# Spectral sums and products of a long convolution moved from GpSimd to VectorE, with the transforms in another order

## The edit

The transforms are ordered turns, taps, then for each block of frequencies the signal's and the filter's spectra. The sums, the differences and all four products are VectorE's, placed behind steps 8 and 10 to 14; nothing of them stands behind step 15 any more. GpSimd's functions for them are gone. The odd halves of the spectra lie in other buffers.

```diff
--- before.py
+++ after.py
@@ -475,9 +475,8 @@
 
 
         uses1 = [("turn", j) for j in range(4)]
-        uses1 += [("u", part, f, odd) for part in range(2) for f in range(2) for odd in range(2)]
         uses1 += [("tap", t, half) for t in range(4) for half in range(2)]
-        uses1 += [("k", part, f, odd) for f in range(2) for part in range(2) for odd in range(2)]
+        uses1 += [(of, part, f, odd) for f in range(2) for of in "uk" for part in range(2) for odd in range(2)]
 
 
         HY_AHEAD = 6
@@ -494,11 +493,13 @@
                 at += 1
         assert at >= len(uses1)
 
-        odd_parts = {("u", part, f): big[:, 28 + f, :] for part in range(2) for f in range(2)}
-        odd_parts.update({("k", part, f): ring_f[:, 0, 2 * f + part] for part in range(2) for f in range(2)})
-
-
-        BEHIND = {12: [("product", 0, 1)], 15: [("product", 1, 1), ("times", 0), ("times", 1)]}
+        odd_parts = {("u", part, f): k_spec[part][2 * f] for part in range(2) for f in range(2)}
+        odd_parts.update({("k", part, 0): k_spec[part][3] for part in range(2)})
+        odd_parts.update({("k", part, 1): ring_f[:, 0, part] for part in range(2)})
+
+
+        BEHIND = {8: [("mirrored", 0)], 10: [("sums", 0), ("product", 0, 0)], 11: [("mirrored", 1), ("product", 0, 1)],
+                  12: [("sums", 1), ("times", 0)], 13: [("product", 1, 0)], 14: [("product", 1, 1), ("times", 1)]}
         NARROW = 2
         head_root = gain[:, 0:4]
 
@@ -669,29 +670,6 @@
             me.e = eng
             g = nc.gpsimd
 
-            def filter_sums(part, f):
-
-                eng.wait_ge(S("fill_read").sem, fill_at["k", part, f, 1])
-                plus, minus = (k_spec[part][2 * f + i] for i in range(2))
-                odd = odd_parts["k", part, f]
-                me.count(g.tensor_tensor(plus, minus, odd, ALU.add).then_inc(me.done.sem, 1), me.done)
-                eng.wait_ge(*me.own())
-                me.count(g.tensor_tensor(minus, minus, odd, ALU.subtract).then_inc(S("filter_sums").sem, 1), S("filter_sums"))
-                eng.wait_ge(*me.own())
-
-            def product(f, mirror):
-
-                i = 2 * f + mirror
-                ur, us, kr, ks = u_spec[0][:, i, :], u_spec[1][:, i, :], k_spec[0][i], k_spec[1][i]
-                ss, sr = ring_f[:, 0, 0], ring_f[:, 0, 1]
-                for to, x, y in ((ss, us, ks), (sr, us, kr), (us, ur, ks), (ur, ur, kr)):
-                    me.count(g.tensor_tensor(to, x, y, ALU.mult).then_inc(me.done.sem, 1), me.done)
-                    eng.wait_ge(*me.own())
-                me.count(g.tensor_tensor(us, us, sr, ALU.add).then_inc(me.done.sem, 1), me.done)
-                eng.wait_ge(*me.own())
-                me.count(g.tensor_tensor(ur, ur, ss, ALU.subtract).then_inc(S("first_products").sem, 1), S("first_products"))
-                eng.wait_ge(*me.own())
-
             def pad_queries(hd):
 
                 if hd < 2:
@@ -726,26 +704,10 @@
                             place_of_n, loaded, _ = ada_place(n)
                             eng.dma_start(place_of_n, a["ada%d" % layer][m - LATE_AT if layer == 0 else m]).then_inc(loaded.sem, 16)
 
-            def mirrored(part, f):
-
-                eng.wait_ge(S("fill_read").sem, fill_at["u", part, f, 1])
-                plus, minus = (u_spec[part][:, 2 * f + i, :] for i in range(2))
-                odd = odd_parts["u", part, f]
-                me.count(g.tensor_tensor(plus, minus, odd, ALU.add).then_inc(me.done.sem, 1), me.done)
-                eng.wait_ge(*me.own())
-                me.count(g.tensor_tensor(minus, minus, odd, ALU.subtract).then_inc(S("mirrored").sem, 1), S("mirrored"))
-                eng.wait_ge(*me.own())
-
             load_columns(mixed)
             for hd in range(1, HEADS1):
                 pad_queries(hd)
-            for part in range(2):
-                for f in range(2):
-                    mirrored(part, f)
-            for f in range(2):
-                for part in range(2):
-                    filter_sums(part, f)
-                product(f, 0)
+
             def lru_inputs(l):
 
                 for t in range(KD):
@@ -1651,14 +1613,12 @@
                 of, part, f, odd = use
 
                 if odd:
-                    if of == "u" and part:
-                        eng.wait_ge(S("mirrored").sem, f + 1)
                     dst = odd_parts[of, part, f]
                 elif of == "u":
                     dst = u_spec[part][:, 2 * f + 1, :]
                 else:
-                    if (part, f) == (0, 0):
-                        eng.wait_ge(S("mirrored").sem, 4)
+                    if f:
+                        eng.wait_ge(S("filter_sums").sem, 2)
                     dst = k_spec[part][2 * f + 1]
                 act(dst, B(7), ACT.Copy).then_inc(S("fill_read").sem, 1)
                 eng.wait_ge(S("fill_read").sem, fill_at[use])
@@ -1700,7 +1660,7 @@
                     fill(use)
                 if hd and q == 1:
                     oroot1(hd - 1)
-            eng.wait_ge(S("first_products").sem, 2)
+            eng.wait_ge(S("filter_sums").sem, 4)
             split_hi(mixed[4].slot0)
             osq1(HEADS1 - 1)
             oroot1(HEADS1 - 1)
@@ -2477,10 +2437,30 @@
                     me.count(v.tensor_tensor(taps_diff[:, t, :], sq[:, 1, :], t1[:], ALU.subtract).then_inc(S("taps_used").sem, 1), S("taps_used"))
                     eng.wait_ge(*me.own())
 
+            def mirrored(f):
+
+                for part in range(2):
+                    eng.wait_ge(S("fill_read").sem, fill_at["u", part, f, 1])
+                    plus, minus = (u_spec[part][:, 2 * f + i, :] for i in range(2))
+                    odd = odd_parts["u", part, f]
+                    me.count(v.tensor_tensor(plus, minus, odd, ALU.add).then_inc(me.done.sem, 1), me.done)
+                    eng.wait_ge(*me.own())
+                    me.count(v.tensor_tensor(minus, minus, odd, ALU.subtract).then_inc(me.done.sem, 1), me.done)
+                    eng.wait_ge(*me.own())
+
+            def filter_sums(f):
+
+                for part in range(2):
+                    eng.wait_ge(S("fill_read").sem, fill_at["k", part, f, 1])
+                    plus, minus = (k_spec[part][2 * f + i] for i in range(2))
+                    odd = odd_parts["k", part, f]
+                    me.count(v.tensor_tensor(plus, minus, odd, ALU.add).then_inc(me.done.sem, 1), me.done)
+                    eng.wait_ge(*me.own())
+                    me.count(v.tensor_tensor(minus, minus, odd, ALU.subtract).then_inc(S("filter_sums").sem, 1), S("filter_sums"))
+                    eng.wait_ge(*me.own())
+
             def product(f, mirror):
 
-                eng.wait_ge(S("mirrored").sem, 4)
-                eng.wait_ge(S("filter_sums").sem, 2 * f + 2)
                 i = 2 * f + mirror
                 ur, us, kr, ks = u_spec[0][:, i, :], u_spec[1][:, i, :], k_spec[0][i], k_spec[1][i]
                 me.count(v.tensor_tensor(t1[:], us, ks, ALU.mult).then_inc(me.done.sem, 1), me.done)
@@ -2496,7 +2476,6 @@
 
             def times(f):
 
-                eng.wait_ge(S("first_products").sem, f + 1)
                 for part in range(2):
                     plus, minus = u_spec[part][:, 2 * f, :], u_spec[part][:, 2 * f + 1, :]
                     me.count(v.tensor_tensor(k_spec[part][2 * f], plus, minus, ALU.add).then_inc(me.done.sem, 1), me.done)
@@ -2544,7 +2523,11 @@
                 for use in plan[n][2]:
                     fill(use)
                 for what in BEHIND.get(n, ()):
-                    if what[0] == "product":
+                    if what[0] == "mirrored":
+                        mirrored(what[1])
+                    elif what[0] == "sums":
+                        filter_sums(what[1])
+                    elif what[0] == "product":
                         product(what[1], what[2])
                     else:
                         times(what[1])
```

## The computation

```python
def _long_conv(u, k2, bias):
    l = u.shape[1]
    uf = u.astype(jnp.float32)
    U = jnp.fft.rfft(uf, n=2 * l, axis=1)
    K = jnp.fft.rfft(k2, axis=0)
    y = jnp.fft.irfft(U * K[None], n=2 * l, axis=1)[:, :l]
    return (y + uf * bias.astype(jnp.float32)).astype(u.dtype)

def _hyena(p, conv_w, conv_b, filt, bias):
    p = _short_conv3(p, conv_w, conv_b)
    x0, x1, v = jnp.split(p, 3, axis=-1)
    return x0 * _long_conv(v * x1, filt, bias)
...
w = p[:, :, 0] - lam * p[:, :, 1]          # p: two softmaxes of each head
return jnp.einsum("bhqk,bkhd->bqhd", w.astype(v.dtype), v)
```

## Where the time went without the edit

| | before |
|---|---|
| median of three executions | 2501.95 us (2499.27 to 2502.16) |
| span of the profiled execution, first to last instruction | 2495.9 us |
| TensorE busy | 2433.6 us, 98% |
| VectorE busy | 1708.5 us, 68% |
| ScalarE busy | 991.9 us, 40% |
| GpSimd busy | 164.0 us, 7% |
| mean granted clock of TensorE, share of full speed | 0.997 |
| chain that ended last, by engine | PE 80%, DVE 11%, ACT 3%, issue 3%, DMA 2% |

### Its profile

How to read it: one execution, slowest core, us unless ns; L and a number is a source line. 1 busy time by engine, 2 the same in 40 slices (tenths; PEclk the granted TensorE clock), 3 DMA queues, 4 the chain that set the end, 5 groups by cost and what they waited for, 6 DMA issues and landing times.

```text
span 2495.9 us, 28198 instructions
## 1 busy us (share of the span) xinstructions
PE 2433.6 (98%) x11057; PEld 1952.2 (78%) x11057; DVE 1708.5 (68%) x2247; ACT 991.9 (40%) x1332; POOL 164.0 (7%) x236
## 2 busy tenths in 40 slices
PE   7999899999999999999999999999999999999998
PEld 4876368888888888888778788888877787888887
DVE  7985687865658955668987785554699876733334
ACT  4244334522423522333855443122348554421221
POOL 0100240000000000000000000000001000000000
PEclk9999999999999999999999999999999999999999
DMA  8431003555552454553211235554532112223222
GB/s 331 174 115 59 17 30 119 191 182 202 177 208 82 161 182 164 173 174 125 91 62 56 79 107 163 175 185 150 178 120 78 53 47 85 101 78 117 87 89 86
DMA packets 67291, 315.42 MB, mean 126 GB/s; under 512 B 7223, under 2 KB 14775, under 8 KB 45144
## 3 DMA queue, kind: packets, MB, share of 16 engines
q1 hardware_dynamic: 41816, 221.34, 25.6%
q0 software_dynamic: 25344, 92.29, 11.5%
HBM read 311.50 MB, written 2.10 MB: 126 GB/s over the span
## 4 chain that ended last, share of the span: by engine, by line
PE 80%; DVE 11%; ACT 3%; issue 3%; DMA 2%; SPq 0%; POOL 0%; DVEq 0%; ACTq 0%
PE psum L780 22%; PE psum L782 22%; PE psum L781 22%; PE psum L1286 3%; PE psum L1011 2%; PE psum L1271 1%; DVE w_lo L2081 1%; DMA big<-in_ada_first 1%; PE psum L1067 1%; PE psum L1157 1%; PE psum L954 1%; DMA w_raw<-in_w 1%; PE psum L1342 1%; ACT w_hi L1468 1%; DVE cols L2404 1%
## 5 line engine op out<-in xcount | busy, mean ns | idle before, releaser
L2081 DVE TENSOR_TENSOR w_lo<-w_raw,w_hi 128x2048 fp32r<-128x2048 f32 (+1 forms) x192 | 419.0, 2183 | 320.7 <-ACT w_hi L1468 318.2
L780 PE MATMUL psum<-x_hi,w_hi 128*128 128x512 f32 x1568 | 617.0, 393 | 7.4 <-DVE w_lo L2081 5.3
L782 PE MATMUL psum<-x_hi,w_lo 128*128 128x512 f32 x1568 | 610.3, 389 | 0.0
L781 PE MATMUL psum<-x_lo,w_hi 128*128 128x512 f32 x1568 | 610.1, 389 | 0.0
L1468 ACT ACTIVATE w_hi<-w_raw 128x2048 fp32r<-128x2048 f32 (+1 forms) x192 | 350.5, 1825 | 490.2 <-DMA w_raw<-in_w 489.5
L781 PE MATMUL psum<-hidden_lo,w_hi 128*128 128x512 f32 (+1 forms) x971 | 375.4, 387 | 0.0
L780 PEld LDWEIGHTS psum<-x_hi,w_hi 128*128 128x128 f32 x1568 | 294.4, 188 | 73.4 <-DVE w_lo L2081 8.9
L780 PE MATMUL psum<-hidden_hi,w_hi 128*128 128x512 f32 (+1 forms) x907 | 351.2, 387 | 0.0
L782 PE MATMUL psum<-hidden_hi,w_lo 128*128 128x512 f32 (+1 forms) x907 | 350.5, 386 | 0.0
L781 PEld LDWEIGHTS psum<-x_lo,w_hi 128*128 128x128 f32 x1568 | 294.4, 188 | 63.6 <-issue 3.1
L782 PEld LDWEIGHTS psum<-x_hi,w_lo 128*128 128x128 f32 x1568 | 294.3, 188 | 61.3
(11 more groups left out here) (496 smaller groups left out, 3440.8 us busy)
## 6 DMA issues: line engine op xcount, KB each, us to landing
w_raw<-in_w SPq DMA_DIRECT2D x160, 1024.0 KB, 4.9
ada_w<-in_ada POOLq DMA_DIRECT2D x158, 512.0 KB, 3.9
w_raw<-in_w SPq DMA_DIRECT2D x32, 704.0 KB, 4.0
big<-in_ada POOLq DMA_DIRECT2D x18, 512.0 KB, 5.4
big<-in_ada_first SPq DMA_DIRECT2D x8, 1024.0 KB, 13.0
extra<-in_w_uq SPq DMA_DIRECT2D x8, 384.0 KB, 3.2
residual<-in_xT SPq DMA_DIRECT2D x2, 1024.0 KB, 6.8
cond_row<-in_c_row SPq DMA_DIRECT2D x4, 512.0 KB, 4.7
```

The source lines that it names most:

```text
L780: mm(o, w_h, x_h, start=first, stop=False)
L781: mm(o, w_h, x_l, start=False, stop=False)
L782: return mm(o, w_l, x_h, start=False, stop=last)
L2081: v.tensor_tensor(wl[:, r, 0:n], raw[:, r, 0:n], wh[:, r, 0:n].bitcast(f32), ALU.subtract).then_inc(w_split.sem, 1)
```

## On the chip

Run time went up by 1.4%.

| | before | after |
|---|---|---|
| median | 2501.51 us (2499.27 to 2502.16, 4 executions) | 2536.1 us (2535.36 to 2539.14, 4 executions) |
| ratio to before | | 1.014, 95% interval 1.0126 to 1.0154 |
| span of the profiled execution | 2495.9 us | 2537.3 us |
| mean granted clock of TensorE | 0.997 | 0.985 |
| VectorE busy | 1708.5 us | 1717.6 us |

A forecast was written before the change was run, and what follows sets the result against it. VectorE's in-order attention steps were taken to bound the kernel. The last combinations' 26.5 us plus 23.5 us of added work made 50 against 42.4, 7.6 us later, other parts about zero: 2508.5 us, range 2498 to 2515.

The forecast's parts named there:

- The path from VectorE to TensorE: Attention steps: VectorE runs maxima, combination, then work put behind it, in order; TensorE's transposes wait for each combination.
- the order's price: Blocks before the last combinations: filter taps turn faster than spectra in TensorE's queue but wait for VectorE; roughly cancels.
- the end: Behind the last combination: VectorE's work shrinks from 9.1 to 6.6 us, returning nothing, since TensorE has its own 11.1 us.
- The blocks before: Blocks ahead of the last five combinations: gains and losses of the new order of taps and spectra should roughly cancel.
- The last combinations: From the reciprocal after combination 11 to the end of combination 15: 42.4 us become 50, ending 7.6 us later.
- The count of VectorE's operations: Sums, products and halves behind combinations 11 to 14: 7.0, 7.0, 5.4 and 4.1 us, together 23.5 us.
- the sum: Last combinations: 42.4 us without an 8.1 us product, about 5 us GpSimd lengthening, some 3 us waits leaves 26.5; plus 23.5 is 50.
- The relief from GpSimd: Last combinations on VectorE: without GpSimd's sums and products the other operations lose about 5 us of lengthening.

## Review

### Why the prediction was wrong

The measured loss is 34.6 us, five times the 7 us that were predicted. That the kernel becomes slower, and that the work added to VectorE in the last steps is one reason, was right. The path from VectorE to TensorE, the order's price and the end were not. The lengths below are of single profiled executions, in which the loss up to the inverse transform is 37.3 us.

**Main cause.** In these steps VectorE's queue is served in order, and work of the convolution in it holds up what TensorE waits for. The prediction had "TensorE's transposes wait for each combination" as the path, and before the change they did wait, 1.3 and 0.9 us for the last two. In the changed kernel TensorE stood still elsewhere: 7.1 and 5.0 us ahead of filter taps, whose shared bank VectorE reads itself; 8.4 and 3.4 us ahead of spectra, whose shared bank ScalarE reads behind exponentials that wait for VectorE's maxima; 3.7 us for head 2's root and 4.7 us for head 2. Its idle time between step 5 and the inverse transform grew from 13.6 to 38.2 us, and the same 352 instructions took 118.1 us instead of 105.3, since the clock was lower behind the standstills (granted 0.86 on average between steps 10 and 15, where it was 1.00 before). The spectral work itself, done on 8 of 512 columns with every wait and the order kept, takes 15.5 us over the kernel before instead of 34.6; putting back the old order of the transforms, with all work left on VectorE, takes 22.1; putting the last product behind head 2 as well takes 17.7. So the new order and the amount of work on VectorE each make a part of the loss.

**The blocks before, said to cancel (about 0 us): 13.1 us.** The prediction weighed "filter taps turning faster than spectra in TensorE's queue but waiting for VectorE" as equal. They aren't: the new order brings the taps to steps 6 and 7, where VectorE has the combination and a 3.35 us reciprocal (step 6) or the combination and a head (step 7) in its queue ahead of the reading of the tap. TensorE stood still 7.1 and 5.0 us, and its granted clock fell from 1.00 to 0.50, from 2.4 to 1.2 GHz. A tap then took 2.07 us instead of 1.12. With the old order, and all sums on VectorE, this stretch took 64.8 us against 77.0, and 63.9 before the change. With the standstills filled by products of no use, the taps stayed at 1.12 us; the products were too many to gain time. The Trainium skill, "TensorE: Matmul & The Clock Gate", section "HAM oscillation — how this bites in real kernels", describes standstills between groups of products that let the clock fall to half, each time anew; the trace agrees, with 0.50 after both standstills.

**The last combinations, said to become 7.6 us longer: 16.7 us.** The count of VectorE's operations was good; its waits were not. From the reciprocal to the end of combination 15 59.1 us were measured, where 50 were predicted. VectorE's waits in this stretch were 12.9 us; the sum left 3.8 of the 6.8 us that they were before. 7.4 us are one wait that the sum lacked. The second filter sums stand behind combination 13 and need the last spectrum, which TensorE does after values of 6.35 us and the step's transposes. VectorE stood still from 348.3 to 355.7 us with the next maxima behind it in its queue. The prediction added the work and left out when its data come. The wait alone isn't the price, though: with the operations cut to 8 columns VectorE still waited 5.4 us for this spectrum, and steps 10 to 15 took 46.2 us instead of 62.3 (44.8 before). This part is the duration of the moved work and what it pushes back: each ten operations (7.0 us) stand ahead of the maxima, ScalarE's exponentials wait for these, and TensorE waits for ScalarE's reading of the bank behind them, 8.4 us at the first and 3.4 at the second. After the 8.4 us a spectrum took 3.78 us instead of 1.98. The sum has small slips as well: 42.4 less 8.1, 5 and 3 is 26.3 and not 26.5, the stretch holds four combinations and not five, and 2508.5 us is 6.6 above the median then known and not 7.6. None of them explains the miss.

**The end, said to return nothing and cost nothing: 6.7 us.** The prediction noted that the last product "goes ahead of head 2" and then counted TensorE's own 11.1 us as fixed. They aren't fixed: the values of head 3 need the bank that head 2 empties, so head 2 behind 6.6 us of products let TensorE stand still 4.7 us, and the values took 6.87 us instead of 5.42. With only this product put back behind head 2, this stretch took 10.4 us instead of 17.0, and the kernel 28.4 us over the kernel before instead of 34.6; the 95% intervals of the two ratios overlap slightly, and the length in the trace is what shows this part.

**The relief from GpSimd, said to be about 5 us: real and small.** By the rows of the kernel before, the operations other than the product were 4.9 us longer beside GpSimd, as predicted. A multiply of VectorE that took 1.64 us beside GpSimd's operations takes 0.69 us without them. The Trainium skill, "SBUF — State Buffer", section "Who interferes with whom", says that a VectorE instruction with two inputs in SBUF contends with a GpSimd instruction that reads SBUF; the trace agrees, with 1.64 against 0.69 us. Over the whole program the relief is an estimated 10 us: 28 operations of 0.69 us came to VectorE, 19.3 us, and its busy time grew by 9.1. But GpSimd's spectral work, 39.5 us by the fall of its busy time, ran beside the rest, and the change gave that up.

**The range.** 2498 to 2515 us came from one chain, that of VectorE's queue. The standstills of TensorE named above weren't in it, nor was the lower clock behind them. With the old order and head 2 first 17.7 us are left. The trace shows 15.5 of them up to the inverse transform, 13.5 between steps 10 and 15, where TensorE stood still 5.9 us ahead of a spectrum and 6.8 us ahead of head 2's root. What stays open: the rest lies behind the inverse transform's start and wasn't followed, and how many microseconds of the early loss are clock and how many are wait rests on a loose estimate (about 7.5 of 13.1, give or take 3).

### What to carry to other kernels

Before work is moved to an engine that serves its queue in order, list for every moved operation what stands behind it there and which other engine waits for that: a bank to be emptied, maxima or a head to be finished can cost more than the operation. Follow the wait through a third engine too, as ScalarE's reading of the bank here. Then ask when the operation's data come, since a wait in the middle of the queue holds up everything behind it. An engine that works beside the others at half the speed, as GpSimd did here (mostly 1.27 us for an operation that takes VectorE 0.69), can still be the better place.

### What the runs showed of the hardware

- A standstill of TensorE of 5.0 or 7.1 us cost more than itself: the granted clock was 0.50 in the stretches from 252 to 264 us, though TensorE was busy again from 255.4 us on, and a tap there took 2.07 us instead of 1.12. After the standstill of 8.4 us a spectrum's four instructions took 3.78 us instead of 1.98.
- A product of 128x128 by 128x128 in float32 appears as two instructions and takes 0.229 us at full clock, so that 48 of them last 11.0 us.
- One instruction can be the longest thing in a queue: a reciprocal of 128x512 float32 on VectorE takes 3.35 us, a multiply of the same shape 0.69 us.
